# Feature-major gates and branch sums in a two-layer hybrid decoder trunk, with GpSimd's additions moved

## What was changed

Gates are computed feature-major in slabs of two or three blocks of 128 features; VectorE scales them as it empties the banks, and ScalarE applies the sigmoid in four pieces per layer. The branch products are feature-major too, in blocks as the output projection uses them; VectorE multiplies and adds them in that layout, ScalarE takes the high part of the sum, VectorE the low part, and the `yT` transposes are gone. `a_v` is projected feature-major within A1 and turned by two transposes (`avT`). B2 and B3 become three slabs of 256 columns. GpSimd's additions are gone: the first norm sums all eight blocks on TensorE, the other two have one fold on VectorE. The input arrives in three transfers.

```diff
 SLABS = {
-    "C4": (3840, SW, [("g", 0, 1, "cg", 0), ("t", 0, 16, 370), ("t", 1, 16, 370)]),
+    "C4": (3840, GRANK + 2 * P, [("g", 0, 1, "cg", 0), ("f", 0, 2, "gates", 0)]),
...
-    "A1": (A0 + 384, 384, [("f", 0, 1, "aq", 3), ("f", 1, 1, "ak", 0), ("t", 0, 256, 128), ("t", 1, 256, 128)]),
+    "A1": (A0 + 384, 384, [("f", 0, 1, "aq", 3), ("f", 1, 1, "ak", 0), ("f", 2, 1, "avf", 0)]),
...
-    "B2": (B0 + 768, 384, [("f", 0, 2, "bk", 2), ("t", 0, 256, 128), ("t", 1, 256, 128)]),
-    "B3": (B0 + 1152, 384, [("t", 0, 0, 384), ("t", 1, 0, 384)]),
+    "B2": (B0 + 768, 256, [("f", 0, 2, "bk", 2)]),
+    "B3": (B0 + 1024, 256, [("t", 0, 0, 256), ("t", 1, 0, 256)]),
+    "B4": (B0 + 1280, 256, [("t", 0, 0, 256), ("t", 1, 0, 256)]),
 }
-for _g in range(1, 8):
-    SLABS[f"G{_g}"] = (3840 + SW * _g, SW, [("t", 0, 0, SW), ("t", 1, 0, SW)])
+GATE_BLOCKS = [(0, 2), (2, 3), (5, 3), (8, 3), (11, 3), (14, 3), (17, 3), (20, 2), (22, 2)]
+for _g, (_at, _n) in list(enumerate(GATE_BLOCKS))[1:]:
+    SLABS[f"G{_g}"] = (G0 + P * _at, P * _n, [("f", 2 * _b, min(2, _n - 2 * _b), "gates", _at + 2 * _b) for _b in range((_n + 1) // 2)])
...
-WCOLS = [(0, 352), (352, 352), (704, 320)]
+
 OCOLS = [(0, 384), (384, 384), (768, 256)]
...
-SQ_DONE = (2, 5, 6)
-SQ_BLOCKS = ((0,), (0,), (0, 4, 5, 6, 7))
+SQ_DONE = (2, 5, 7)
+SQ_BLOCKS = (tuple(range(KD)), (0, 1, 2, 6, 7), (0, 1, 4, 5, 6, 7))
...
 # GpSimd
-            for h in range(2):
-                pool.wait_ge(sq_done, h + 1)
-                link(fold(4 * h, 4 * h + 2, 2))
-                link(fold(4 * h, 4 * h + 1, 1))
-            fold(0, 4, 1).then_inc(sq_folded, 1)
...
 # ScalarE
-            act.dma_start(xf[:, 0:4, :], t["x"][:, 0:4, :]).then_inc(s_x[0], 16)
-            act.dma_start(xf[:, 4:8, :], t["x"][:, 4:8, :]).then_inc(s_x[1], 16)
+            for q in range(2):
+                act.dma_start(xf[:, 2 * q:2 * q + 2, :], t["x"][:, 2 * q:2 * q + 2, :]).then_inc(s_x[q], 16)
...
+                        if name in ("G6", "G7", "G8"):
+                            g = int(name[1]) - 1
+                            first = 0 if name == "G6" else GATE_BLOCKS[g][0]
+                            slab_read(act, l, f"G{g}")
+                            some = gates[:, first:sum(GATE_BLOCKS[g]), :]
+                            act.activation(some, some, ACT.Sigmoid).then_inc(gates_done, 1)
...
+                    elif name == "branch" and i >= 6:
+                        k0, k1 = OCOLS[i - 6][0] // P, sum(OCOLS[i - 6]) // P
+                        act.wait_ge(y_ready, y_banks(l, i - 6))
+                        act.activation(hT_hi[:, k0:k1, :], xT[:, k0:k1, :], ACT.Copy).then_inc(y_hi_done, 1)
...
 # VectorE
+            def fold_squares(m, to, of, n):
+
+                dve.wait_ge(sq_done, SQ_DONE[m] - 1)
+                dve.tensor_tensor(xT[:, to:to + n, :], xT[:, to:to + n, :], xT[:, of:of + n, :], ALU.add).then_inc(sq_folded, 1)
...
+            def y_rest(l, s):
+
+                k0, k1 = OCOLS[s][0] // P, sum(OCOLS[s]) // P
+                dve.wait_ge(y_hi_done, 3 * l + s + 1)
+                dve.tensor_tensor(hT_lo[:, k0:k1, :], xT[:, k0:k1, :], hT_hi[:, k0:k1, :].bitcast(F32), ALU.subtract).then_inc(y_lo_done, 1)
...
-                        for tt in range(TT):
-                            projected(dve, p + tt)
-                            gate = buf["gates"][:, tt, b * D + c0:b * D + c0 + w]
-                            out = xhat[:, tt, c0:c0 + w]
-                            tmp = pT[:, 2 * tt:2 * tt + 2, :].rearrange("p a b -> p (a b)")[:, 0:w]
-                            dve.tensor_tensor(out if b == 0 else tmp, proj_bank(p + tt)[:, 0:w], gate,
-                                              ALU.mult).then_inc(proj_free[(p + tt) % BANKS], 1)
+                        for n, j, m in bank_blocks(p, k1 - k0):
+                            projected(dve, n)
+                            gate, out, part = gates[:, KD * b + k0 + j:KD * b + k0 + j + m, :], xT[:, k0 + j:k0 + j + m, :], weighed[:, 3 * (i % 2) + j:3 * (i % 2) + j + m, :]
+                            dve.tensor_tensor(part if b else out, bank_of(n, m), gate, ALU.mult).then_inc(proj_free[n % BANKS], 1)
                             if b:
-                                proj_read(dve, p + tt)
-                                dve.tensor_tensor(out, out, tmp, ALU.add).then_inc(y_ready, 1)
+                                proj_read(dve, n)
+                                dve.tensor_tensor(out, out, part, ALU.add).then_inc(y_ready, 1)
+                        if i == 8:
+                            y_rest(l, 2)
...
 # TensorE
-            def rows_T(a, src, banks, k0=0):
...
-                        for tt in range(TT):
-                            if i == 8 and tt == 1:
-                                pe.wait_ge(y_ready, 12 * l + 10)
-                                rows_T(FIRST[l, ("yT", 0)][2], xhat, 2)
-                            for k in range(4):
-                                ins = token_major(proj_bank(p + tt)[:, 0:w], oT_hi[:, b, k, tt * P:(tt + 1) * P],
-                                                  oT_lo[:, b, k, tt * P:(tt + 1) * P], wh[:, k, :], wl[:, k, :], k == 0, k == 3)
+                        for k in range(4):
+                            for blk in range(blocks):
+                                if k == 0 and blk % 2 == 0:
+                                    proj_take(p + blk // 2)
+                                cols = slice(blk * P, (blk + 1) * P)
+                                ins = feature_major(proj_bank(p + blk // 2)[:, (blk % 2) * T:(blk % 2 + 1) * T], oT_hi[:, b, k, :],
+                                                    oT_lo[:, b, k, :], wh[:, k, cols], wl[:, k, cols], k == 0 and blk % 2 == 0, k == 3)
...
+                        for tt in range(TT):
+                            ins = pe.transpose(aux_bank(a)[:, tt * P:(tt + 1) * P], buf["avf"][:, 0, tt * P:(tt + 1) * P], ident[:, :])
...
-                                if step == ("up", 0) and k == 3:
+                                if step == ("up", 0) and k == 1:
+                                    sum_squares(1, FIRST[l, ("norm2", 0)][2])
+                                if step == ("up", 0) and k == 5:
                                     spread_scale(1, FIRST[l, ("norm2", 0)][2])
...
-                        if step == ("gate", 0):
-                            sum_squares(1, FIRST[l, ("norm2", 0)][2])
```

More of the change, by code:

```diff
@@ L51 @@
     "A0": (A0, 384, [("f", 0, 2, "aq", 0), ("f", 2, 1, "aq", 2)]),
-    "A1": (A0 + 384, 384, [("f", 0, 1, "aq", 3), ("f", 1, 1, "ak", 0), ("t", 0, 256, 128), ("t", 1, 256, 128)]),
+    "A1": (A0 + 384, 384, [("f", 0, 1, "aq", 3), ("f", 1, 1, "ak", 0), ("f", 2, 1, "avf", 0)]),
     "B0": (B0, 384, [("f", 0, 2, "bq", 0), ("f", 2, 1, "bq", 2)]),
     "B1": (B0 + 384, 384, [("f", 0, 1, "bq", 3), ("f", 1, 2, "bk", 0)]),
-    "B2": (B0 + 768, 384, [("f", 0, 2, "bk", 2), ("t", 0, 256, 128), ("t", 1, 256, 128)]),
-    "B3": (B0 + 1152, 384, [("t", 0, 0, 384), ("t", 1, 0, 384)]),
-}
-for _g in range(1, 8):
-    SLABS[f"G{_g}"] = (3840 + SW * _g, SW, [("t", 0, 0, SW), ("t", 1, 0, SW)])
-GATE0 = SW - GRANK
+    "B2": (B0 + 768, 256, [("f", 0, 2, "bk", 2)]),
+    "B3": (B0 + 1024, 256, [("t", 0, 0, 256), ("t", 1, 0, 256)]),
+    "B4": (B0 + 1280, 256, [("t", 0, 0, 256), ("t", 1, 0, 256)]),
+}
+GATE_BLOCKS = [(0, 2), (2, 3), (5, 3), (8, 3), (11, 3), (14, 3), (17, 3), (20, 2), (22, 2)]
+for _g, (_at, _n) in list(enumerate(GATE_BLOCKS))[1:]:
+    SLABS[f"G{_g}"] = (G0 + P * _at, P * _n, [("f", 2 * _b, min(2, _n - 2 * _b), "gates", _at + 2 * _b) for _b in range((_n + 1) // 2)])
 PIECES = {
-    "C4": [(0, GATE0, "gates", 0)],
     "C1": [(0, 256, "cv", 0)],
@@ L67 @@
     "C3": [(0, 384, "cr", 128)],
-    "A1": [(0, 128, "av", 0)],
-    "B2": [(0, 128, "bv", 0)],
-    "B3": [(0, 384, "bv", 128)],
-}
-for _g in range(1, 8):
-    PIECES[f"G{_g}"] = [(0, SW, "gates", GATE0 + SW * (_g - 1))]
-WCOLS = [(0, 352), (352, 352), (704, 320)]
+    "B3": [(0, 256, "bv", 0)],
+    "B4": [(0, 256, "bv", 256)],
+}
 OCOLS = [(0, 384), (384, 384), (768, 256)]
@@ L100, in mixer_steps @@
 def mixer_steps(l):
-    names = ["norm", "C4", "C0", "z", "C1", "bT", "C2", "C3"] + (["xrows"] if l else []) + ["kdT", "aT", "A0", "u", "A1", "oC", "swap",
-             "B0", "S0", "B1", "B2", "P0", "S1", "V0", "oCT", "B3", "G1", "P1", "S2", "V1", "G2", "G3",
-             "P2", "S3", "V2", "G4", "G5", "P3", "G6", "V3", "G7"]
+    names = ["norm", "C4", "C0", "z", "C1", "bT", "C2"] + (["xrows"] if l else []) + ["C3", "kdT", "aT", "A0", "u", "A1", "oC", "swap", "avT",
+             "B0", "S0", "B1", "B2", "B3", "P0", "S1", "V0", "oCT", "B4", "G1", "P1", "S2", "V1", "G2", "G3",
+             "P2", "S3", "V2", "G4", "G5", "P3", "G6", "V3", "G7", "G8"]
     out = [(n, 0) for n in names]
-    out += [("branch", n) for n in range(8)] + [("yT", 0), ("branch", 8), ("yT", 1)]
+    out += [("branch", n) for n in range(9)]
```

(165 more changed lines are left out.)

2 lines of the change are left out of this document (removed).

## What the kernel has to compute

```python
# per layer, h = rms_norm(x), widths of the columns of w_in:
# a_q 512, a_k 128, a_v 128, b_q 512, b_k 512, b_v 512, c_q 256, c_k 256, c_v 512, c_r 512, c_g 16, gates 3072
(a_q, a_k, a_v, b_q, b_k, b_v, c_q, c_k, c_v, c_r, c_g, gates) = jnp.split(h @ w_in, split_idx, axis=-1)
o_a = swa_sink_attention(a_q, a_k, a_v, sinks)      # 256 x 512
o_b = moba_attention(b_q, b_k, b_v)                 # 256 x 512
o_c = gla_attention(...)                            # 256 x 512, normed and gated by silu(c_r)
g = jax.nn.sigmoid(gates).reshape(B, S, 3, 1024)
y = g[:, :, 0] * (o_a @ w_branch_a) + g[:, :, 1] * (o_b @ w_branch_b) + g[:, :, 2] * (o_c @ w_branch_c)
x = x + y @ w_o
h = rms_norm(x, norm2_g[l])
x = x + (swiglu(h, ...) if l == 0 else moe_swiglu(h, ...))   # dense 2816, then 8 experts of 1408, top 2
# after both layers: rms_norm(x, final_norm_g)
```

## The kernel as it stood

| what | value |
|---|---|
| median of 3 runs | 1092.31 us (1089.91 to 1092.91) |
| the profiled execution | 1086.97 us, span of the records 1085.2 us |
| TensorE matmul (PE) | 1048.2 us busy, 97% of the span |
| TensorE weight load (PEld) | 862.5 us, 79% |
| VectorE (DVE) | 510.2 us, 47% |
| ScalarE (ACT) | 410.1 us, 38% |
| GpSimd (POOL) | 36.5 us, 3% |
| DMA | 255.31 MB, mean 235 GB/s |

### Profiler output for the unedited kernel

One profiled execution on the slowest core, in us unless ns is written; L12 is line 12 of the kernel. 1 busy time (PEld: TensorE's weight loads), 2 busy tenths in 40 slices (PEclk: granted clock), 3 DMA queues, 4 the chain that ended last, 5 costly groups with the idle time before them and its releaser, 6 DMA issues.

```text
span 1085.2 us, 20844 instructions
## 1 busy us (share of the span) xinstructions
PE 1048.2 (97%) x9115; PEld 862.5 (79%) x9115; DVE 510.2 (47%) x721; ACT 410.1 (38%) x642; POOL 36.5 (3%) x73
## 2 busy tenths in 40 slices
PE   3999999999999999999999999999999999999996
PEld 3999999999999999999999999895554563563552
DVE  5465765377666665475566554745111111111112
ACT  5563576534544344347455583351111011011012
POOL 6000000000200000010000000010000000000000
PEclk9999999999999999999999999998999999999999
DMA  6453445564656566645344447887999999999991
GB/s 226 136 159 116 146 124 157 149 191 150 200 178 187 154 205 203 191 150 174 117 127 138 146 144 250 304 335 248 391 401 398 402 403 398 401 405 398 400 366 41
DMA packets 126905, 255.31 MB, mean 235 GB/s; under 512 B 7361, under 2 KB 76001, under 8 KB 126818
## 3 DMA queue, kind: packets, MB, share of 16 engines
q1 hardware_dynamic: 125954, 251.89, 66.6%
q10 hardware_dynamic: 864, 2.11, 0.5%
HBM read 252.93 MB, written 1.05 MB: 234 GB/s over the span
## 4 chain that ended last, share of the span: by engine, by line
PE 88%; DMA 3%; DVE 3%; SPq 2%; ACT 2%; POOL 1%; issue 1%; DVEq 0%; ACTq 0%; POOLq 0%
PE ps L1577 32%; PE ps L1572 9%; PE ps L1574 9%; PE ps L1573 9%; PE ps L1566 9%; PE ps L1568 9%; PE ps L1567 9%; SPq L553 2%; DMA e_ring<-in_moe_w_down 1%; POOL xhat L656 1%; DMA raw<-in_w_o 1%; DMA raw<-in_w_in 1%; DVE w_lo L995 1%; ACT w_hi L709 1%; PE ps L1792 0%
## 5 line engine op out<-in xcount | busy, mean ns | idle before, releaser
L995 DVE TENSOR_TENSOR w_lo<-raw,w_hi 128x1536 fp32r<-128x1536 f32 (+3 forms) x149 | 250.0, 1700 | 148.2 <-ACT w_hi L709 148.1
L709 ACT ACTIVATE w_hi<-raw 128x1536 fp32r<-128x1536 f32 (+3 forms) x149 | 208.3, 1420 | 120.9 <-DMA raw<-in_w_in 50.4
L1577 PE MATMUL ps<-e_ring,xe 128*32 128x352 f32 (+2 forms) x2560 | 199.2, 461 | 0.0
L1577 PEld LDWEIGHTS ps<-e_ring,xe 128*32 128x32 f32 x2560 | 105.9, 110 | 82.9 <-issue 55.7
L1566 PE MATMUL ps<-w_hi,hT_hi 128*128 128x386 f32 (+4 forms) x496 | 161.9, 326 | 0.0
L1568 PE MATMUL ps<-w_hi,hT_lo 128*128 128x386 f32 (+4 forms) x496 | 161.6, 326 | 0.0
L1567 PE MATMUL ps<-w_lo,hT_hi 128*128 128x386 f32 (+4 forms) x496 | 161.4, 325 | 0.0
L1572 PE MATMUL ps<-hT_hi,w_hi 128*128 128x256 f32 (+1 forms) x352 | 102.9, 292 | 10.7 <-DVE hT_lo L1044 9.4
L1577 PE MATMUL ps<-e_ring,ehT 128*32 128x512 f32 x880 | 101.3, 593 | 0.8 <-DMA e_ring<-in_moe_w_down 0.8
L1572 PE MATMUL ps<-h_hi,w_hi 128*128 128x256 f32 x352 | 99.3, 282 | 0.0
L1574 PE MATMUL ps<-hT_hi,w_lo 128*128 128x256 f32 (+1 forms) x352 | 99.2, 282 | 0.0
(11 more groups left out here) (327 smaller groups left out, 1446.6 us busy)
## 6 DMA issues: line engine op xcount, KB each, us to landing
e_ring<-in_moe_w_gate SPq DMA_DIRECT2D x64, 704.0 KB, 12.0
e_ring<-in_moe_w_up SPq DMA_DIRECT2D x64, 704.0 KB, 12.3
e_ring<-in_moe_w_down SPq DMA_DIRECT2D x88, 512.0 KB, 11.9
raw<-in_w_in SPq DMA_DIRECT2D x40, 768.0 KB, 4.4
raw<-in_w_in SPq DMA_DIRECT2D x31, 772.0 KB, 4.3
raw<-in_ffn_w_gate SPq DMA_DIRECT2D x12, 768.0 KB, 4.5
raw<-in_ffn_w_up SPq DMA_DIRECT2D x12, 768.0 KB, 4.4
raw<-in_ffn_w_down SPq DMA_DIRECT2D x12, 768.0 KB, 4.5
```

What stands on the lines that cost most here:

```text
L709: act.activation(slot(n, "hi", k), slot(n, "raw", k), ACT.Copy).then_inc(hi_done, 1)
L995: dve.tensor_tensor(slot(n, "lo", k), slot(n, "raw", k), slot(n, "hi", k).bitcast(F32), ALU.subtract).then_inc(lo_done, 1)
L1577: return pe.matmul(out, lhsT, rhs, start=start, stop=stop, skip_group_check=True)
```

## Measured

Change in run time: -0.87%.

| | before | after |
|---|---|---|
| median | 1091.11 us (4 runs, 1089.62 to 1092.91) | 1080.80 us (4 runs, 1079.18 to 1082.04) |
| ratio | 1 | 0.9913, 95% interval 0.9892 to 0.9933 |
| span of the trace | 1085.2 us | 1079.2 us |

By the medians the kernel is about 10 us faster.

What follows compares the result with a forecast made beforehand. TensorE was taken to bound the mixer, priced by matmul starts. Gains 9.8 + 4 + 4 + 8 less costs 3.5, 2.8, 1.5 and 3 gave 15 us, so 1092.3 became 1077 us, range 1070 to 1085.

Steps and rivals of the forecast that it cites:

- main gain: Mixer slabs A1, B2 and B3 recut so that 256 columns move: 9.8 us saved over both layers.
- The start: First norm: the 7.0 us that GpSimd's folds held TensorE go, with 1.5 us taken back around the input's arrival.
- the added sums of squares: Norms: fewer folds leave 24 more one-column sums on TensorE at 0.115 us each, a cost of 2.8 us in all.
- less cover for the input: Start of the kernel: less work covers the input's arrival, so 1.5 us of the gain is taken back.
- The step that failed: Branch sum before the output projection: its VectorE and ScalarE chain should hide behind the matmuls; 3 us of new waits allowed.
- The transposes of the sum: Ahead of the output projection: 32 y transposes at about 0.13 us go, saving 4 us.
- the waits ahead of them: TensorE's waits before the y transposes go too, saving 4.0 us.
- new waits: Allowance of 3 us for the y chain and for gate evacuation on VectorE, 47% busy.
- The gates in feature blocks, with the branches: Gates as 576 matmuls a layer (68.1 us) instead of 384 (66.7); with the branches a cost of 3.5 us, both layers.
- The added sums at the second norm and at layer 1: Part of the 24 more one-column sums at 0.115 us each, priced at 2.8 us in all.

## Afterwards

### Why the forecast held its range though one step of it failed

The forecast was 15 us faster, and the result lay in its range. Its main gain was right; one step was wrong by 12 us, and that the range held all the same is in good part luck.

**The main cause of the gain: the short matmuls are gone.** The forecast priced a 128-column matmul nearly as high as one of 256 columns and expected 9.8 us over both layers from recutting slabs A1, B2 and B3 (groups of columns of the input weights) so that 256 columns move. With these three slabs put back as before, all else changed, the kernel took 0.9994 of the time of before (0.9976 to 1.0011) instead of 0.9913 (0.9892 to 0.9933): 8.8 us, nearly the whole measured gain. The traces show the same: the stretches that hold these slabs took 4.5 and 4.4 us longer. In that run's trace the matmuls of 128 columns start 0.11 us apart and those of 256 columns 0.12 us; A1 took 11.1 us instead of 8.6. The Trainium skill, page "TensorE: Matmul & The Clock Gate", section "LDWEIGHTS (loading the stationary operand)", puts the load of a stationary operand of P columns at P/1.2 ns, which makes an estimate of 107 ns for the 128 columns here. The trace agrees: in A1 no two matmuls followed each other faster than about 0.11 us, but for the second of each group of six short ones, which starts 0.05 to 0.07 us behind the first.

**The start.** The forecast took the 7.0 us wait for GpSimd, less the added sums of squares (1.6 us) and less cover for the input (1.5 us), as 3.9 us. C0, the first slab behind the spreading of the norm factor, began 6.5 us earlier (at 25.7 instead of 32.2 us), of which about 2.6 us are gate columns put off to later slabs (114 columns of a gate slab's 386, which took 8.6 us): 3.9 us net. That the net came out as forecast is luck, since two of its terms were wrong and cancelled. The forecast read 20 records in 2.29 us as 20 sums at 0.115 us, but a float32 sum leaves two records: the 16 sums after left 32 and took 3.5 us, 0.22 us each, so that the 14 added ones cost 3.1 us and not 1.6. And the input cost nothing more: TensorE's waits for it sum to 9.4 us in both traces. The clock wasn't in the sum either: before, TensorE ran at half clock behind the 7.0 us wait until about 30 us; after, only from 21.7 to 25.0 us, behind the sums. With GpSimd's fold of the first norm put back alone the kernel took 0.9945 of before (0.9926 to 0.9964), TensorE waited 4.6 us for it, the norm factor was spread 2.3 us later, and the branches of both layers began 2.6 and 3.0 us later.

**The step that failed: the chain of the branch sum.** The input of the output projection is the sum of the gated branches, and TensorE wants it as a high part and a low part. The forecast said that the four steps from a branch product to these parts (multiply and add on VectorE, high copy on ScalarE, low part on VectorE) would hide behind the matmuls, and allowed 3 us of new waits in all. It counted VectorE's share of busy time (47%) and not the order on ScalarE's queue. The transposes of the sum (4 us) and the waits ahead of them (4.0 us) did go as said, but new waits of 10.1 us came, and the two stretches with branches and output projection grew by 7.1 us (60.25 to 64.32 and 62.26 to 65.24 us) where the forecast had them shrink by 5 (4 and 4 less 3).

The trace shows how. ScalarE had the high copy of one part of the sum ahead of the next weight split (the rounding of the next weights to their high part), so it stood (3.95 us at the first copy, 4.81 us at the second) until VectorE had added that part up. VectorE's low part of these weights then came late, and the next part's products stood behind it. One turn took 7.03 us where the 36 matmuls of a part need 4.3 us. The Trainium skill, page "TensorE: Matmul & The Clock Gate", section "Architectural detail: the array is 16× 32×32, not 1× 128×128", says that the queues of ScalarE and VectorE are strictly first in, first out. The trace agrees: the split started only behind the copy, at 236.3 us. With the first two copies moved behind the split that follows them, and nothing else changed, the split started at 232.7 us, a turn took 4.66 us, the waits fell from 10.1 to 0.6 us, and the kernel took 1068.16 us, 0.9793 of before. VectorE was as busy as ever in that run (519 us), so its load was not the cause; but it went through the 4.66 us turn without a pause and has no room left there.

**The clock behind the waits.** The same run puts the price of these waits above their length. The two stretches shrank by 13.7 us, the waits in them by 9.5. After the wait of 3.6 us in layer 0 TensorE ran at a granted clock of 0.50 (1.2 of 2.4 GHz), with matmuls of 256 columns 0.21 us apart instead of 0.12, from 247.5 to 253.7 us; without the waits the clock stayed at 1.00 there. At the full pace these 28 matmuls take 2.8 us less, and the eight behind the wait of 3.0 us in layer 1 take 1.3 us less: some 4 us, which is what the waits themselves leave open.

**Smaller terms.** The gates in feature blocks, with the branches, were to cost 3.5 us. Two gate slabs took 17.12 us for 768 columns against 17.07 us for 772, under 1% more, so about 1 us for all; one branch of layer 0 took 11.3 us in either layout (from its first matmul to the first of the next). The added sums at the second norm and at layer 1 cost 2.2 us and not 1.2, by the two records of each. A gain that the forecast hadn't named: TensorE waited 1.0 us for ScalarE's copies of the probabilities before and no longer does.

**Why the total came close.** By these terms the 15 us shrink to about 5: 12 lost at the branch sum and 1 at the later sums, 2 won back at the gates and 1 at the probabilities. The two traces do differ by 6.0 us only. But 5 us less than the 1092.3 us that the forecast started from is 1087 us, outside its range of 1070 to 1085. The medians differ by 10.3 us, and a good part of this is the spread of before: in a later series it had a median of 1088.73 us over 19 runs, from 1085.72 to 1094.27 us, so that the forecast started some 3.6 us too high. That the range held is luck to this extent.

**What stays open.** What drives the spread of before was not tried. No run put back the token-major gates, the transposes of the sum or their waits alone; what they cost is read from the windows of the two traces.

### What to carry to other kernels

Price matmuls by the distance between their starts, in which every change of the stationary operand counts: pieces that moved 128 columns cost nearly what pieces of 256 did (0.11 and 0.12 us), so recut them or choose the layout that makes the moving side long. Where a change puts a step that waits for another engine on a queue that also feeds the splits of the weights, follow that queue in order: a step that waits belongs behind the work that doesn't, and an engine's share of busy time says nothing on this. Count what one operation leaves in the trace before its mean is used as a price.

### What the runs showed of the hardware

A pause of 3.6 us within the output projection was followed by 6.1 us at half clock, one of 3.0 us by 2.7 us, so that removing 9.5 us of waits gave 13.7 us. A one-column float32 sum over 128 rows left two records and took 0.22 us, more than a matmul of 256 columns of the split parts (fp32r in the trace), whose starts are 0.12 us apart. A matmul of 128 columns of the split parts started 0.11 us behind the one before it, hardly sooner than one of 256.
